# Dilated attention with two heads per step in the two halves of TensorE's array, mask and maximum in one VectorE operation, and one set of banks

### What does this kernel compute?

```python
ATTN_PATTERNS = ((128, 1), (512, 4), (2048, 16))      # window, dilation
ATTN_HEADS_PER_GROUP = 4
def dilated_attention_branch(u, positions, q_norm_g, k_norm_g):
    ...
    q = partial_rope(rmsnorm(q, q_norm_g), positions)
    k = partial_rope(rmsnorm(k, k_norm_g), positions)
    ...
    for gi, (window, dilation) in enumerate(ATTN_PATTERNS):
        hs = slice(gi * ATTN_HEADS_PER_GROUP, (gi + 1) * ATTN_HEADS_PER_GROUP)
        o, l = dilated_window_attention(q[:, hs], k[:, hs], v[:, hs], dilation, window // (2 * dilation))
        outs.append(o)
        lses.append(l)
    alpha = jax.nn.softmax(jnp.stack(lses), axis=0)
    o = jnp.sum(alpha[..., None] * jnp.stack(outs).astype(jnp.float32), axis=0)
```

### What was edited?

Four steps take the place of eight units; a step has two heads of the same query block. Their score matmuls alternate between rows 0 to 63 (banks 0, 1) and rows 64 to 127 (banks 2, 3), and their value matmuls alternate between the two 64-column halves of bank 7. One set of score banks serves all steps, so the scores of step s+1 wait until both heads of step s are masked. Twelve turns fill three banks and are evicted 512 wide, each bank when its four tiles are there. Scale, mask and maximum are one `tensor_tensor_reduce` for each bank, with a reduction of the two partial maxima behind it; the mask holds -8e30, since it is now scaled by 1/8 as well. The turned tiles move to slots 12 and 13 of the ring, which are free there. The filler matmuls (`keep_warm`) are 12 in the first step instead of 7, and there are four more in front of the last values.

```diff
@@ -2691,19 +2692,23 @@
     k.close()
 
 
-def hybrid_attention(k, qk, v_tok, dilated, lent, out, fin):
+def hybrid_attention(k, qk, v_tok, dilated, lent, wide, out, fin):
 
 
     nc = k.nc
     S = k.counter
-    units = [(qb, hs) for qb in range(TT) for hs in range(4)]
-    N = len(units)
-    score = [lent[:, i * 768:(i + 1) * 768] for i in range(3)]
-    pT = [lent[:, 2304 + i * 768:2304 + (i + 1) * 768].rearrange("p (i n) -> p i n", i=6) for i in range(2)]
-    sums = lent[:, 3840:3848]
+    steps = [(qb, hp) for qb in range(TT) for hp in range(2)]
+    N = len(steps)
+    score = [lent[:, i * 768:(i + 1) * 768] for i in range(4)]
+    pT = [wide[:, i * 1536:(i + 1) * 1536].rearrange("p (i n) -> p i n", i=12) for i in range(2)]
+    sums = lent[:, 3072:3104].rearrange("p (i n) -> p i n", i=4)
     scores_done, scores_out, max_ready = S("tile_done"), S("tile_out"), S("max_ready")
     exp_done, prob_ready = S("exp_done"), S("prob_ready")
     turn_done, turn_out, o_done, o_out = S("turn_done"), S("turn_out"), S("o_done"), S("o_out")
+
+    def slot(s, e):
+        return 2 * (s % 2) + e
+
     with nc.Block() as block:
         @block.sync
         def _(sp):
@@ -2712,118 +2717,126 @@
 
         @block.tensor
         def _(pe):
-            def scores(i):
-                qb, hs = units[i]
-                rows = head_slice(hs % 2)
-                if i >= 2:
-                    pe.wait_ge(*scores_out.at(i - 1))
+            def scores(s):
+                qb, hp = steps[s]
+                if s >= 1:
+                    pe.wait_ge(*scores_out.at(2 * s))
                 for w in range(3):
-                    t = (4 * w + hs) // 2
-                    b = k.bank[2 * (i % 2) + w // 2]
-                    mm = nc.tensor.matmul(b[:, (w % 2) * T:(w % 2) * T + T], qk[rows, t, qb * P:(qb + 1) * P],
-                                          qk[rows, 6 + t, :], start=True, stop=True)
-                mm.then_inc(*scores_done.up())
-
-            def turn(i):
-                pe.wait_ge(*prob_ready.at(i + 1))
-                if i >= 1:
-                    pe.wait_ge(*turn_out.at(i))
-                for j in range(6):
-                    mm = nc.tensor.transpose(k.bank[4 + j // 3][:, (j % 3) * P:(j % 3 + 1) * P],
-                                             score[i % 3][:, j * P:(j + 1) * P], k.t("ident"))
-                mm.then_inc(*turn_done.up())
-
-            def values(i):
-                _, hs = units[i]
-                half = head_slice(hs % 2)
-                pe.wait_ge(*turn_out.at(i + 1))
-                if i >= 2:
-                    pe.wait_ge(*o_out.at(i - 1))
+                    for e in range(2):
+                        rows = head_slice(e)
+                        b = k.bank[2 * e + w // 2]
+                        mm = nc.tensor.matmul(b[:, (w % 2) * T:(w % 2) * T + T],
+                                              qk[rows, 2 * w + hp, qb * P:(qb + 1) * P],
+                                              qk[rows, 6 + 2 * w + hp, :], start=True, stop=True)
+                        if w == 2:
+                            mm.then_inc(*scores_done.up())
+
+            def turn(s):
+                if s >= 1:
+                    pe.wait_ge(*turn_out.at(3 * s))
+                for j in range(12):
+                    if j % 6 == 0:
+                        pe.wait_ge(*prob_ready.at(2 * s + j // 6 + 1))
+                    mm = nc.tensor.transpose(k.bank[4 + j // 4][:, (j % 4) * P:(j % 4 + 1) * P],
+                                             score[slot(s, j // 6)][:, (j % 6) * P:(j % 6 + 1) * P], k.t("ident"))
+                    if j % 4 == 3:
+                        mm.then_inc(*turn_done.up())
+
+            def values(s):
+                _, hp = steps[s]
+                pe.wait_ge(*turn_out.at(3 * s + 3))
+                if s >= 1:
+                    pe.wait_ge(*o_out.at(s))
                 for j in range(6):
                     w, kb = j // 2, j % 2
-                    mm = nc.tensor.matmul(k.bank[6 + i % 2][half, 0:P],
-                                          v_tok[:, kb, (4 * w + hs) * HD:(4 * w + hs + 1) * HD], pT[i % 2][:, j, :],
-                                          start=(j == 0), stop=(j == 5))
+                    for e in range(2):
+                        h = 4 * w + 2 * hp + e
+                        mm = nc.tensor.matmul(k.bank[7][head_slice(e), 0:P], v_tok[:, kb, h * HD:(h + 1) * HD],
+                                              pT[s % 2][:, 6 * e + j, :], start=(j == 0), stop=(j == 5),
+                                              skip_group_check=True)
                 mm.then_inc(*o_done.up())
 
             scores(0)
-            scores(1)
-            for i in range(N):
-                if i + 2 < N:
-                    scores(i + 2)
-                if i == 0:
-                    keep_warm(k, k.bank[7], 7)
-                if i == N - 1:
+            for s in range(N):
+                if s == 0:
+                    keep_warm(k, k.bank[7], 12)
+                if s + 1 < N:
+                    scores(s + 1)
+                if s == N - 1:
+                    values(s - 1)
+                    pe.wait_ge(*scores_out.at(2 * N))
                     keep_warm(k, k.bank[0], 4)
-                turn(i)
-                if i >= 1:
-                    values(i - 1)
+                turn(s)
+                if 1 <= s < N - 1:
+                    values(s - 1)
+            keep_warm(k, k.bank[0], 4)
             values(N - 1)
 
         @block.scalar
         def _(act):
-            def exponents(i):
-                act.wait_ge(*max_ready.at(i + 1))
-                nc.scalar.activation(score[i % 3], score[i % 3], ACT.Exp, bias=sums[:, i % 2:i % 2 + 1],
-                                     accum_out=sums[:, 2 + i % 2:3 + i % 2]).then_inc(*exp_done.up())
-
-            def turned_out(i):
-                act.wait_ge(*turn_done.at(i + 1))
-                if i >= 2:
-                    act.wait_ge(*o_done.at(i - 1))
-                for b in range(2):
-                    last = nc.scalar.activation(pT[i % 2][:, 3 * b:3 * b + 3, :],
-                                                k.bank[4 + b][:, 0:3 * P].rearrange("p (i n) -> p i n", i=3),
-                                                ACT.Copy)
-                last.then_inc(*turn_out.up())
+            def exponents(s):
+                for e in range(2):
+                    own = sums[:, slot(s, e), :]
+                    act.wait_ge(*max_ready.at(2 * s + e + 1))
+                    nc.scalar.activation(score[slot(s, e)], score[slot(s, e)], ACT.Exp, bias=own[:, 0:1],
+                                         accum_out=own[:, 1:2]).then_inc(*exp_done.up())
+
+            def turned_out(s):
+                if s >= 2:
+                    act.wait_ge(*o_done.at(s - 1))
+                for b in range(3):
+                    act.wait_ge(*turn_done.at(3 * s + b + 1))
+                    nc.scalar.activation(pT[s % 2][:, 4 * b:4 * b + 4, :],
+                                         k.bank[4 + b][:, :].rearrange("p (i n) -> p i n", i=4),
+                                         ACT.Copy).then_inc(*turn_out.up())
 
             exponents(0)
-            for i in range(N):
-                if i + 1 < N:
-                    exponents(i + 1)
-                turned_out(i)
+            for s in range(N):
+                turned_out(s)
+                if s + 1 < N:
+                    exponents(s + 1)
 
         @block.vector
         def _(dve):
             v = nc.vector
             link = linker(dve, S("dve_step"))
 
-            def masked(i):
-                qb, _ = units[i]
-                s, b = score[i % 3], 2 * (i % 2)
-                if i >= 3:
-                    dve.wait_ge(*turn_done.at(i - 2))
-                dve.wait_ge(*scores_done.at(i + 1))
-                v.scalar_tensor_tensor(s[:, 0:512], k.bank[b][:, :], HD ** -0.5, dilated[:, qb, 0:512], ALU.mult,
-                                       ALU.add)
-                v.scalar_tensor_tensor(s[:, 512:768], k.bank[b + 1][:, 0:T], HD ** -0.5, dilated[:, qb, 512:768],
-                                       ALU.mult, ALU.add).then_inc(*scores_out.up())
-                dve.wait_ge(*scores_out.last())
-                v.tensor_reduce(sums[:, i % 2:i % 2 + 1], s, AX, ALU.max, negate=True).then_inc(*max_ready.up())
-
-            def divided(i):
-                dve.wait_ge(*exp_done.at(i + 1))
-                inv = sums[:, 4 + i % 2:5 + i % 2]
-                link(v.reciprocal(inv, sums[:, 2 + i % 2:3 + i % 2]))
-                v.tensor_scalar(score[i % 3], score[i % 3], inv, None, ALU.mult).then_inc(*prob_ready.up())
-
-            def values_out(i):
-                qb, hs = units[i]
-                half = head_slice(hs % 2)
-                dve.wait_ge(*o_done.at(i + 1))
-                v.tensor_copy(out[half, hs // 2, qb * P:(qb + 1) * P], k.bank[6 + i % 2][half, 0:P])\
-                    .then_inc(*o_out.up())
```

(48 more changed lines are left out.)

### What does the profiler show before the change?

One profiled execution on the slowest core, in us unless ns is written; L12 is line 12 of the kernel. 1 busy time (PEld: TensorE's weight loads), 2 busy tenths in 40 slices (PEclk: granted clock), 3 DMA queues, 4 the chain that ended last, 5 costly groups with the idle time before them and its releaser, 6 DMA issues. The chain is left out here.

```text
span 2371.2 us, 46296 instructions
## 1 busy us (share of the span) xinstructions
PE 2194.0 (93%) x21366; PEld 1340.2 (57%) x21366; DVE 664.2 (28%) x1235; ACT 316.7 (13%) x713; POOL 23.2 (1%) x21
## 2 busy tenths in 40 slices
PE   6999999999999999999999999899999997777775
PEld 5788888887634344443535344678889862212221
DVE  6863222345501101011001012345554331111110
ACT  2431000144200000000000000243132110000000
POOL 1000000010000000000000000000000000000000
PEclk9999999999999999999999999999999998777777
DMA  9668555701699999999999999533300679999998
GB/s 397 254 252 339 210 219 213 316 24 72 253 397 413 406 402 419 404 420 399 420 398 419 390 419 418 219 131 133 142 26 4 253 320 421 422 421 421 421 421 361
DMA packets 111468, 734.45 MB, mean 310 GB/s; under 512 B 12768, under 2 KB 16128, under 8 KB 36640
## 3 DMA queue, kind: packets, MB, share of 16 engines
q1 hardware_dynamic: 109328, 724.42, 75.4%
q0 software_dynamic: 1152, 4.19, 0.4%
q10 hardware_dynamic: 784, 2.75, 0.3%
HBM read 721.20 MB, written 10.09 MB: 308 GB/s over the span
## 5 line engine op out<-in xcount | busy, mean ns | idle before, releaser
L1550 PE MATMUL bank<-ring,moe_xg 128*32 128x512 f32 (+1 forms) x6144 | 580.8, 540 | 0.6 <-DVE moe_xg L1706 0.6
L1550 PEld LDWEIGHTS bank<-ring,moe_xg 128*32 128x32 f32 x6144 | 199.1, 110 | 377.2 <-issue 375.1
L1561 PE MATMUL bank<-ring,moe_turned 128*32 128x256 f32 x5376 | 291.5, 379 | 0.0
L1561 PEld LDWEIGHTS bank<-ring,moe_turned 128*32 128x32 f32 x5376 | 174.7, 110 | 117.1 <-issue 3.1
L1104 PE MATMUL bank<-h_chan,ring 128*128 128x256 f32 x896 | 195.6, 379 | 1.4 <-ACT h_chan L505 1.4
L1104 PEld LDWEIGHTS bank<-h_chan,ring 128*128 128x128 f32 x896 | 170.2, 190 | 24.7 <-issue 1.6
L2055 PE MATMUL bank<-ring,late 128*32 128x512 f32 x696 | 119.2, 784 | 54.5 <-DMA ring<-stream 54.4
L1745 DVE TENSOR_TENSOR moe_hidden<-moe_silu,bank 128x512 f32<-128x512 f32 (+1 forms) x48 | 26.9, 616 | 481.8 <-PE bank L1550 481.8
L2502 PE MATMUL bank<-h_chan,ring 128*128 128x256 f32 x672 | 148.0, 380 | 1.9 <-DVE h_chan L2607 1.9
L2502 PEld LDWEIGHTS bank<-h_chan,ring 128*128 128x128 f32 x672 | 127.0, 190 | 23.0 <-issue 6.3
L2055 PEld LDWEIGHTS bank<-ring,late 128*32 128x32 f32 x696 | 17.5, 121 | 151.2 <-DMA ring<-stream 131.3
(11 more groups left out here) (458 smaller groups left out, 2020.1 us busy)
## 6 DMA issues: line engine op xcount, KB each, us to landing
ring<-stream SPq DMA_DIRECT2D x257, 1024.0 KB, 22.4
ring<-wide SPq DMA_DIRECT2D x240, 1024.0 KB, 15.9
ring<-wide SPq DMA_DIRECT2D x128, 768.0 KB, 16.2
late<-stream SPq DMA_DIRECT2D x47, 1024.0 KB, 27.0
ada_slots<-stream SPq DMA_DIRECT2D x28, 1024.0 KB, 7.2
h_chan<-stream SPq DMA_DIRECT2D x9, 1024.0 KB, 26.7
rows<-zeros SPq DMA_DIRECT2D x8, 512.0 KB
moe_x_rows<-rows SPq DMA_DIRECT2D x28, 96.0 KB, 8.7
```

The lines of the kernel that those rows point to most:

```text
L1550: mm = self.k.nc.tensor.matmul(banks[r][i * TILE:(i + 1) * TILE, 0:width], self.m.xg[:, r, t * TILE:(t + 1) * TILE], w[:, i, :], start=(t ...
L1561: mm = self.k.nc.tensor.matmul(self.sum_bank[r][q * TILE:(q + 1) * TILE, :], self.m.turned[:, r, n * TILE:(n + 1) * TILE], w[:, f2, q * T: ...
```

### How long did it take before?

| what | value |
|---|---|
| time, median of 3 | 2372.66 us (2371.67 to 2374.9) |
| the profiled execution: time, span | 2373.22 us, 2371.2 us |
| TensorE busy over the span | 2194.0 us (93%) |
| first score matmul; first matmul of the recurrence | 1721.11 us; 1755.65 us |
| 1719 to 1752 us: TensorE, VectorE, ScalarE busy | 29.89, 22.78, 16.09 us of 33 |
| granted clock in 1719 to 1752, in 1752 to 1800 | 1.00, 1.00 |
| DMA share in 1719 to 1752, in 1960 to 2050 | 0.12, 1.01 |
| VectorE masked sums, 512 and 256 wide, mean | 688 and 414 ns |
| VectorE division, 768 wide, mean | 620 ns |
| ScalarE eviction of turned tiles, 384 wide, mean | 488 ns |
| ScalarE readout of the exponentials' sum, mean | 187 ns |

### What did the forecast say?

TensorE was taken to bound the 34.5 us attention stage; afterwards a chain of 4.8 us per step: 7 us, three steps of 4.8 and 3 us give 24.5 us, 10 us less, so 2363 us, range 2359 to 2371.

### Did it help?

New time over old: 0.9975, so close to no change.

The changed kernel takes 2369.01 us (median of 20, 2365.94 to 2371.94) against 2375.03 us for the kernel before in the same comparison: ratio 0.9975, interval 0.9969 to 0.9981, or 6.0 us less. The profiled execution took 2366.68 us with a span of 2362.8 us (before 2373.22 and 2371.2 us).

The account below looks back on a forecast made before the run.

Parts of the forecast that it names:

- TensorE was the limit there: Old attention stage: TensorE sets the time with nothing beside it, 3.74 us per head, 34.5 us for eight heads.
- 7 us to the end of the first turns: Start of the new attention stage: 7 us until the first turns are done, as before the change.
- three steps of 4.8: New attention stage: three two-head steps, each a chain of eviction, exponentials, division, turns and hand-overs, about 4.8 us.
- 3 us behind: End of the new attention stage: 3 us for the last eviction and values.
- TensorE's 4.6 us: TensorE's work per two-head step if pairs overlap fully: scores 1.5, turns 1.6, values 1.45 us, against 7.5.
- Full overlap of the halves: Attention matmuls: two heads issued alternately overlap fully, so a step costs TensorE 4.6 us against 7.5.
- the 10 us "should arrive at the end": Stages behind attention: serial, the last bound by weight loads that hang on attention, so its 10 us shorten the launch.
- The way to the other side: Attention: full-precision halves do not overlap, waits add to TensorE's 7.6 us, about 9 us per step; slower by over 0.2%: 0.07.
- The 2378 us: Launch time forecast if halves do not overlap and a step takes about 9 us.

### Why the forecast of the stage held and that of the launch did not

**The main cause.** The kernel is faster because its attention stage, which runs alone between two serial stages, went from 34.5 to 25.1 us. Two parts of the change did this together. Issuing the matmuls of two heads alternately on the two halves of the array makes the pair as short as one: 12 score records in 1.57 us, where one head's 6 took 1.56, and 24 value records in 1.53 us, where 12 took 1.52. With the heads issued one after the other, all else kept, the stage took 30.3 us and the launch 2372.2 us. The joined mask and maximum takes 0.95 us per head off VectorE and adds 0.15 us and two readouts of 0.08 us. With the maximum apart again, all else kept, the stage took 30.05 us, in steps of 5.75 us of which VectorE was idle for 0.37, and the launch took 2371.3 us. TensorE's clock fell to 1.2 GHz for a few microseconds in that stage, but VectorE did not wait for the matmuls it made slow.

**What each part is worth depends on the other.** Without alternation TensorE sets the pace, and without the joined operation VectorE does; where the other part was there, each was worth about 5 us. The joined operation alone in the old order shortened the stage by only 1.6 us (32.95), as TensorE's steady 3.75 us per head set the pace, and the launch did not change measurably (ratio 1.0002, 0.9992 to 1.0012). The forecast had said that TensorE was the limit there; that held. The two-head code with alternation and the maximum apart was 4.5 us shorter than the old stage; how much of that is the alternation and how much the rest of the new structure is not shown, as the two-head code without either part was not run.

**The size of the stage was forecast rightly, its steps in part by luck.** Forecast: 7 us to the end of the first turns, three steps of 4.8, 3 us behind. Measured: 7.3, then 14.6 for three steps, then 3.2. The 4.8 us was put down to a chain through all engines, a little longer than TensorE's 4.6 us. But the steps were uneven, 4.2, 4.6 and 5.9 us between the starts of the turns: the first holds no values, the last holds two sets of them, fillers and a wait of 0.48 us. In the middle one, 4.58 us, TensorE was never idle, so there its own work and not the chain set the time. That the three add up to the forecast is in part luck. Full overlap of the halves was an assumption: the row behind it, two heads' scores of the old kernel in 12 records and 2.07 us, shows overlap in part, and for the values there was no such row. The assumption came true. One reading was wrong without effect: turns were counted among the matmuls that leave part of the array unused, but their rows say 128*128. The Trainium skill, in "TensorEngine Tiling (Array Packing)", section Key Properties, says that different tiles can load weights and multiply in parallel. The trace agrees: the scores of two heads took 1.57 us, those of one head 1.56.

**The step that failed** is that the 10 us "should arrive at the end". The launch gained 6.0 us (ratio 0.9975, 0.9969 to 0.9981), not the forecast 10. The forecast put at nothing what the new code could add behind the stage or behind the span; the runs showed 1.6 us behind the span and 1.8 us within it. (Another 2.4 us between the predicted 2363 and the measured 2369.0 us is the base: the forecast counted from 2372.66 us, the median of three executions, where twenty gave 2375.03.) In the first profile of each kernel nothing was lost in the weight loading of the last stage: from the gather's end to the first output store it took 429.3 us in both. Of the 9.5 us that the stage gained, the missing 3.5 us divide, within rounding, so:

- 1.6 us are outside the profile's span. The kernel before has 2.05 us between its span and its time, the changed one 3.44 to 3.88 us in 20 executions. The trace shows a third packet of instructions 2.4 us behind the second, after the program's last instruction. Nine idle memsets of one element on VectorE, which nothing waits for, made the packet vanish and brought the time outside the span to 1.80 us and the launch to 2367.1 us, ratio 0.9967. So the cost goes with the length of VectorE's program, and not with what the new code computes: the same joined operation, 16 times in the old kernel, left 1.81 us outside. Which engine waits for the packet is not shown. The Trainium skill, in "Runtime: NRT & Kernel Launch", section Instruction fetch mechanics, says that crossing a block of instructions costs one bump of a DMA queue's tail, which is mostly hidden. If the third packet belongs to such a crossing, which no run here shows, then 1.8 us of it were not hidden in this kernel.
- The other 1.8 us lie within the span, and their cause stays open. The span's mean fell by 7.7 us, with an error of about 1.0, for a stage shorter by 9.5, and it fell by 7.7 us again with the nine memsets, in another session. The two profiles of the changed kernel have one visible piece of this: TensorE's 32 gather matmuls at the start of the last stage took 5.4 us at a mean granted clock of 0.68, where before they took 3.8 us at 1.00. That is a fall from 2.4 to 1.2 GHz for part of the stretch, right behind the routing, in which TensorE waits for VectorE several times, as it did in the old kernel at a clock of 1.00. The old kernel with the joined operation had the slow gather too. The changed kernel with nine memsets or with 40 fillers had the fast one, but in these two the clock fell just in front of it, where 16 turning matmuls took 3.63 and 3.42 us instead of 1.97, and the time from the merge's first matmuls to the gather was only 0.1 to 0.2 us over the 65.2 us of the kernel before. So the fall is near this place in all four profiles with the whole change and in one of the other five; whether that is chance is not shown. Nor does the new code always lose time here: from the recurrence's first matmul to the end of the span it took 615.5 us with the 40 fillers, 615.6 in the kernel before, 619.0 and 617.6 in the changed kernel, and 618.3 in the old kernel with the joined operation. The spans of the changed kernel alone run from 2360.6 to 2368.5 us.

**The check on pass-through.** With 40 filler matmuls that made the new stage last 34.0 us, the mean span was 0.45 us under the kernel before for a stage 0.56 us under, and the launch still came out 1.1 us slower in the mean (2376.1 against 2375.0). So with the old stage length the new code loses only what is added behind the span. But the error of that 0.45 us is about 1.2, and against the changed kernel the 8.9 us of filling lengthened the mean span by 7.4 us, with an error of 1.8. Whether stage time passes through the span whole, or about five sixths of it, is not decided.

**The way to the other side**, halves that do not overlap and waits laid behind each other, did not occur: no step took 9 us. Even head by head a step took 6.04 us, and the stage stayed under the old one by 4 us. The 2378 us given for that case does not follow from the forecast's own sum, 7 + 3 x 9 + 3 = 37 us, which is 2.5 us more than the old stage and so 2375 us.

### What carries over to other kernels?

When matmuls use half of the rows or columns of the array, issue the two halves alternately rather than one group after the other, and look at the next engine in the same breath: here taking away the pairing or the relief of VectorE cost about 5 us each, while the second alone had given 1.6. When a change of some microseconds is timed, read the time less the span beside the span: a late instruction packet behind the end can eat a fifth of the gain, and a few idle instructions can take it away. A stage's gain of 10 us in 2370 is of the size of the scatter of single executions, so it is read from the stage's own rows and confirmed by the mean of many.

### What was not expected of the hardware?

- The end of a program has a price that changed with the length of VectorE's part: 1.76 to 1.81 us outside the span in four variants, 2.05 us in the kernel before, and 3.6 us in the changed kernel, its head-by-head variant and its filled one.
- Groups on different halves overlap even when they are issued one after the other: two heads' scores took 2.10 us where one head's alone take 1.56, and two heads' values 2.46 us against 1.52.
- The joined operation with two inputs, one of them in PSUM, costs no more than the masked sum (685 against 688 ns for 512 elements). Its accumulator comes out in a readout of its own of 83 ns, which overlaps the next operation.
- TensorE's granted clock fell to 1.2 GHz for a few microseconds at places that differ from profile to profile. Where it hit the 32 gather matmuls they took 5.4 us instead of 3.7; where it hit the 16 in front of them, the time up to the gather hardly changed.
